# Transposing the normalised tiles of the conv and of the second MLP by DMA

## The chip, the cores and the metric

The kernel runs on all 8 cores of one Trainium2 chip. The metric is the device time in microseconds (us) of the slowest core, as a median of several runs. The cores work on separate tokens and don't exchange data.

## The reference

A streaming encoder trunk of two layers: a pooling mixer with an MLP, then a gated depthwise-convolution mixer with an MLP. There is an RMSNorm before every sub-layer and one at the end. D_MODEL is 1024, D_FF 4096; there are 16384 prompt tokens, 16 meta tokens and 32 x 64 sample tokens.

```python
def conv_mixer(h, hist, w_conv_in, conv_w, w_conv_out):
    z = h @ w_conv_in
    b, c, v = jnp.split(z, 3, axis=-1)
    u = c * v
    uf = jnp.concatenate([hist.astype(u.dtype), u], axis=1)
    y = conv_w[0] * uf[:, 0:L]
    for k in range(1, CONV_WIDTH):
        y = y + conv_w[k] * uf[:, k:k + L]
    return (b * y) @ w_conv_out, uf[:, -(CONV_WIDTH - 1):]

def sqrelu_mlp(h, w_up, w_down):
    a = jax.nn.relu(h @ w_up)
    return (a * a) @ w_down

for i in range(DEPTH):
    h = rmsnorm(x, norm_mix[i])
    dx = pool_mixer(h, ...) if i % 2 == 0 else conv_mixer(h, ...)
    x = x + dx
    x = x + sqrelu_mlp(rmsnorm(x, norm_mlp[i]), w_up[i], w_down[i])
y = rmsnorm(x, norm_final)
```

## The kernel before

Each core keeps its 2306 tokens in SBUF for the whole run, as X: 18 tiles of 128 tokens by 1024 (16 of the prompt, tiles 16 and 17 of the samples) and a halo tile (number 18) of two tokens. The matmuls want the normalised tokens with the model dimension on the partitions, so there is a second tensor hT (128 x 8 x 2306, bf16), which is filled three times: for the first MLP (ni = 1), for the conv (ni = 2) and for the second MLP (ni = 3).

To fill hT for one tile takes two steps. "norm": ScalarE forms the sum of squares and 1/rms (L663 to L670), and GpSimd multiplies the tile by it into one of three bf16 buffers hb (L905). "turn": TensorE transposes the eight 128 x 128 blocks of hb into one PSUM bank by matmuls with an identity (L587), and VectorE copies the bank to hT (L815). GpSimd may write hb again when TensorE has done the "turn" of the tile that was in it.

The weights don't fit, so the work goes in chunks: 8 for the first MLP (512 of the 4096 hidden units each), 4 for the conv (256 of the 1024 channels each), 8 for the second MLP. Each chunk has two weight buffers in turn. SyncE (SP) loads eight f32 pieces of 512 KB per chunk into two staging buffers, and GpSimd converts them to bf16 (L941, L944, L950, L954); SP issues the load of a piece when the piece before last is converted (L981). Within a chunk there are five groups of tokens: the samples with the halo, and then four groups of four tiles. A group's "up" (4 steps of 8 matmuls, L599) or "cin" (2 steps of 24, L625) is interleaved with the "down" (L611) or "cout" (L636) of the group before it. VectorE adds the result of "down" and "cout" to X (L832).

All engines walk through one list of steps, made by plan(), each taking what is its own: the order in every queue is the order of this list. A tile's "norm" is put in soon after the last addition to it in the chunk before, and its "turn" five or more slots later. So the tiles for the conv are normalised and turned while the last chunk of the first MLP ends and the conv begins (about 580 to 660 us), and those for the second MLP while the conv ends and the MLP begins (about 848 to 919 us). The eight PSUM banks are handed out in one ring in the order of the list: "fills" says how many banks a step takes and which engine empties each, and a step waits until the bank eight places back is empty. Counts computes from the list to which value each semaphore must have risen.

Of the kernel before, what the change touches and what calls it, by code (L numbers as in the profile page):

```python
# [12 lines left out]
D = 1024  # L13
DFF = 4096

HALO = 18
# [2 lines left out]
COL = [128 * t for t in range(18)] + [2304]  # L19
XROW = [32 + 128 * t for t in range(18)] + [0]  # L20
NTOK = 2336
NHT = 2306
SAMPLE = 4
GRP = [[0, 1, 2, 3], [4, 5, 6, 7], [8, 9, 10, 11], [12, 13, 14, 15], [16, 17]]
GRP += [[2 * k, 2 * k + 1] for k in range(8)]
# [3 lines left out]
NHB = 3  # L29
# [57 lines left out]


def plan():

# [158 lines left out]
def fills(s):  # L251

    kind = s[0]
    if kind == "pool_band":
        return "DA"
    if kind in ("pool_mix", "conv_state_out"):
        return "DD"
    if kind in ("turn", "up", "down", "cout", "conv_state_in"):
        return "D"
    if kind == "cin":  # L260
        return "ADD"
    return ""


def raises(s):

    kind = s[0]
    f = fills(s)
    r = {"pe": len(f), "dv": f.count("D"), "av": f.count("A")}
    if kind == "pool_h":  # L270
        r["r0"] = 1
        r["h0"] = 2 if s[1] == 15 else 1
        r["h0c"] = 1 if s[1] in (16, 17) else 0
    elif kind == "norm":
        r["rn"] = r["hb"] = 1
    elif kind == "up":
        r["relu"] = 1
    elif kind == "cin":
        r["yy"], r["ys"] = 1, 2
        r["uu"] = 3 if ITS[s[1]][1] == SAMPLE else 1  # L280
    elif kind == "piece":
        r["w"] = 1
    elif kind == "final":
        r["rf"] = 1
        r["fin_p" if final_on_pool(s[1]) else "fin_d"] = 1
    return r
# [6 lines left out]
class Counts:  # L293


    def __init__(self, seq):
        names = "pe dv av r0 h0 h0c rn hb relu uu yy ys w rf fin_p fin_d".split()
        n = dict.fromkeys(names, 0)
        self.before = []
        self.index = {}  # L300
        for i, s in enumerate(seq):
            assert s not in self.index, s
            self.index[s] = i
            self.before.append(dict(n))
            for k, v in raises(s).items():
                n[k] += v
        self.total = n
# [6 lines left out]
def build_program():  # L314
# [111 lines left out]

    in_x = [sem(f"in_x{t}") for t in range(NTILE)]
    in_stage = [sem(f"in_stage{s}") for s in range(2)]
    in_first = [sem(f"in_first{k}") for k in range(8)]
    in_gb0, in_bands, in_bands_s, in_gcols, in_ident, in_wpool, in_spool, in_sconv, in_conv, in_gfin = (  # L430
        sem("in_gb0"), sem("in_bands"), sem("in_bands_s"), sem("in_gcols"), sem("in_ident"), sem("in_wpool"),
# [12 lines left out]
    for i, s in enumerate(seq):  # L444
        if s[0] == "pool_mix":
            added[s[1]] = due("dv", s, 2)
        elif s[0] in ("down", "cout"):
            added[s[2]] = due("dv", s)
        elif s[0] in ("norm", "final"):
            x_added[s] = added[s[1]]  # L450
            hb_turned[s] = last_turn.get(s[-1])
        elif s[0] == "turn":
            last_turn[s[3]] = due("pe", s)
        if s[0] in ("up", "cin", "down", "cout"):
            ci = ITS[s[1]][0]
            it_after[s[1]] = chunk_all[ci] = C.before[i]["pe"] + raises(s)["pe"]
            if s[0] in ("up", "cin"):
                chunk_first[ci] = it_after[s[1]]
# [17 lines left out]
    def w_cout_of(slot):  # L476
        return W[slot][:, 6144:8192].rearrange("p (a f) -> p a f", a=2)

    def ht_ready(it):

        ci, g = ITS[it]
        kind, l, q = CHUNKS[ci]
        ni = 2 if kind == "conv" else (1 if l == 0 else 3)
        return max(due("dv", turn_step[(t, ni)]) for t in GRP[g] + ([HALO] if g == SAMPLE and ni < 3 else []))

    def conv_view(g, ap):
        return ap.rearrange("p (s c) -> p s c", s=4) if g == SAMPLE else ap
# [24 lines left out]
    def program_pe(e):  # L512
# [9 lines left out]
        for i, s in enumerate(seq):  # L522
# [35 lines left out]
            elif kind == "pool_mix":  # L558
# [9 lines left out]
                for half in range(2):  # L568
# [6 lines left out]
                                          dTs[n % 2][:, 2 * g + cb, 0:ROWS[t]],  # L575
                                          wp[:, g, cb, :], start=cb == 0, stop=cb == 1)
                    mm.then_inc(pe_ps, 1)
            elif kind == "turn":
                t, ni, b = s[1:]
                R = ROWS[t]  # L580
                if s == turn_step[(0, 1)]:
# [8 lines left out]
            elif kind == "up":  # L590
                it, fb = s[1:]
                ci, g = ITS[it]
                c0, n = COL[GRP[g][0]], width(it)
                if fb == 0:
                    e.wait_ge(dve_ps, ht_ready(it))
                    e.wait_ge(pool_w, due("w", ("piece", ci, 3)))
                wait_bank(kp)
                for d in range(8):
                    mm = e.matmul(bank(kp)[:, 0:n], w_up_of(ci % 2)[:, d, fb * 128:(fb + 1) * 128],  # L599
                                  hT[:, d, c0:c0 + n], start=d == 0, stop=d == 7)  # L600
                mm.then_inc(pe_ps, 1)
            elif kind == "down":
                it, t, dh = s[1:]
                ci, g = ITS[it]
                R = ROWS[t]
                off = COL[t] - COL[GRP[g][0]]
                e.wait_ge(dve_ps, due("dv", ("up", it, 3)))
                e.wait_ge(pool_w, due("w", ("piece", ci, 7)))
                wait_bank(kp)
                for fb in range(4):  # L610
                    mm = e.matmul(bank(kp)[0:R, :], aT[it % 2][:, fb, off:off + R],  # L611
                                  w_down_of(ci % 2)[:, fb, dh * 512:(dh + 1) * 512], start=fb == 0, stop=fb == 3)
                mm.then_inc(pe_ps, 1)
            elif kind == "cin":
                it, jj = s[1:]
                ci, g = ITS[it]
                c0 = COL[GRP[g][0]]
                if jj == 0:
                    e.wait_ge(dve_ps, ht_ready(it))
                    e.wait_ge(pool_w, due("w", ("piece", ci, 5)))  # L620
                for x, sec in enumerate((2, 1, 0)):
                    n = width(it) if sec else 128 * len(GRP[g])
                    wait_bank(kp + x)
                    for d in range(8):
                        mm = e.matmul(bank(kp + x)[:, 0:n], w_cin_of(ci % 2)[:, sec, d, jj * 128:(jj + 1) * 128],  # L625
                                      hT[:, d, c0:c0 + n], start=d == 0, stop=d == 7)
                    mm.then_inc(pe_ps, 1)
            elif kind == "cout":
                it, t, dh = s[1:]
                ci, g = ITS[it]  # L630
                off = COL[t] - COL[GRP[g][0]]
                e.wait_ge(dve_ps, due("dv", ("cin", it, 1), 2))
                e.wait_ge(pool_w, due("w", ("piece", ci, 7)))
                wait_bank(kp)
                for jj in range(2):
                    mm = e.matmul(bank(kp), gT[it % 2][:, jj, off:off + 128],  # L636
                                  w_cout_of(ci % 2)[:, jj, dh * 512:(dh + 1) * 512], start=jj == 0, stop=jj == 1)
                mm.then_inc(pe_ps, 1)
            elif kind == "conv_state_in":
                e.wait_ge(in_conv, 32)  # L640
                e.wait_ge(in_sconv, 16)
                wait_bank(kp)
                for j in range(8):
                    mm = e.transpose(out=bank(kp)[:, j * 8:(j + 1) * 8], in_=yo[0][0:8, j * 128:(j + 1) * 128],
                                     identity=identf[0:8, 0:8])
                mm.then_inc(pe_ps, 1)
            elif kind == "conv_state_out":
                e.wait_ge(act_u, C.total["uu"])
                for half in range(2):
                    wait_bank(kp + half)  # L650
                    for j4 in range(4):
                        j = 4 * half + j4
                        mm = e.transpose(out=bank(kp + half)[0:10, j4 * 128:(j4 + 1) * 128],
                                         in_=nconvT[:, j * 10:(j + 1) * 10], identity=identf)
                    mm.then_inc(pe_ps, 1)
# [104 lines left out]
    def program_dve(e):  # L760
        e.memset(epsb, EPS).then_inc(dve_set, 1)
        e.memset(hsf, 0.0).then_inc(dve_set, 1)
        for i, s in enumerate(seq):
# [41 lines left out]
            elif kind == "pool_mix":  # L805
                t = s[1]
                R = ROWS[t]
                for dh in range(2):
                    e.wait_ge(pe_ps, kp + dh + 1)
                    x = X[0:R, t, dh * 512:(dh + 1) * 512]  # L810
                    e.tensor_tensor(out=x, in0=bank(kp + dh)[0:R, :], in1=x, op=ALU.add).then_inc(dve_ps, 1)  # L811
            elif kind == "turn":
                t = s[1]
                e.wait_ge(pe_ps, kp + 1)
                e.tensor_copy(out=hT[:, :, COL[t]:COL[t] + ROWS[t]],  # L815
# [69 lines left out]
    def program_pool(e):  # L885
        n_half = 0
        for i, s in enumerate(seq):
# [10 lines left out]
            elif kind == "norm":  # L898
                t, ni, b = s[1:]
                R = ROWS[t]  # L900
                col = stat_col(t, ni)
                if hb_turned[s] is not None:
                    e.wait_ge(pe_ps, hb_turned[s])
                e.wait_ge(act_rn, C.before[i]["rn"] + 1)
                e.tensor_scalar(out=hb[b][0:R, :], in0=X[0:R, t, :], scalar1=rs[0:R, col:col + 1], scalar2=1.0,  # L905
                                op0=ALU.mult, op1=ALU.mult).then_inc(pool_hb, 1)
# [51 lines left out]
    def program_sp(e):  # L958
# [5 lines left out]
        for i, s in enumerate(seq):  # L964
# [9 lines left out]
            elif kind == "piece":  # L974
# [14 lines left out]
                elif piece < 6:  # L989
                    sec, half = piece // 2, piece % 2  # L990
                    c0 = sec * 1024 + q * 256
                    e.dma_start(out=st.rearrange("p (a f) -> p a f", a=4),
                                in_=w_cin[4 * half * 128:(4 * half + 4) * 128, c0:c0 + 256]
                                .rearrange("(a p) f -> p a f", p=128)).then_inc(landed, 16)
                else:
                    r0 = q * 256 + (piece - 6) * 128
                    e.dma_start(out=st, in_=w_cout[r0:r0 + 128, :]).then_inc(landed, 16)
            elif kind == "conv_state_in":
                e.wait_ge(out_npool, 80)
                e.wait_ge(dve_ps, due("dv", turn_step[(HALO, 1)]))  # L1000
# [148 lines left out]
```

## Time and profile before

The median of three runs is 1406.08 us (1405.61 to 1407.31).

| | value |
|---|---|
| profiled execution: time | 1410.02 us |
| profiled execution: span of the slowest core (core 7) | 1408.4 us (cores 1401.4 to 1408.4) |
| TensorE matmuls busy | 1340.5 us, 95% |
| VectorE busy | 869.4 us, 62% |
| ScalarE busy | 394.1 us, 28% |
| GpSimd busy | 302.3 us, 21% |
| DMA traffic | 108.40 MB, mean 77 GB/s |

The rows further down are from the profile of one execution, on its slowest core. PE is TensorE, DVE VectorE, ACT ScalarE, POOL GpSimd, SPq the instruction queue of SyncE. L587 is line 587 of the kernel before. A group is all instructions of one line, engine and shape, with its busy time, the mean of one, and the idle time of the engine ahead of them with what released it.

### The profile page before, as it was taken

What the parts mean: (1) busy time and instruction counts of PE and PEld (TensorE: products, weight loads), DVE (VectorE), ACT (ScalarE), POOL (GpSimd) and SP (SyncE); (2) the same over time, 40 slices, a digit from 0 to 9 for tenths busy, and PEclk for the clock granted to TensorE, in tenths of its full rate; (3) what the DMA queues carried; (4) which work ended last, traced back from release to release, by engine and by line L of the source; (5) the groups of instructions that cost most, each with busy time, mean ns of one, the idle gap of its engine ahead of it and who ended that gap; (6) DMA issues with size and microseconds to landing.
All of it is one profiled execution on the core that took longest, in us unless ns stands there. A gap on an engine that the chain in (4) does not pass through costs nothing.

```text
span 1408.4 us, 24614 instructions; the slowest of 8 cores (1401.4 to 1408.4 us)
## 1 busy us (share of the span) xinstructions
PE 1340.5 (95%) x7344; PEld 683.2 (49%) x7344; DVE 869.4 (62%) x1414; ACT 394.1 (28%) x883; POOL 302.3 (21%) x377
## 2 busy tenths in 40 slices
PE   2699789999999999999999999999999999999997
PEld 2556545444444444454545444544444444444464
DVE  3567655555555555567777777755555555555576
ACT  4555421111111111454222224611111111111155
POOL 1621014020202012334223013512011020201023
PEclk9899999999999999999999999999999999999999
DMA  8450005230304031212222111113031130302024
GB/s 276 161 192 2 10 1 179 61 97 24 120 1 120 17 104 45 77 31 76 76 76 77 44 61 61 62 60 120 18 103 61 61 104 17 120 2 90 1 106 165
DMA packets 48444, 108.40 MB, mean 77 GB/s; under 512 B 3849, under 2 KB 17417, under 8 KB 48322
## 3 DMA queue, kind: packets, MB, share of 16 engines
q1 hardware_dynamic: 45532, 96.96, 21.6%
q10 hardware_dynamic: 2790, 9.88, 2.0%
q8 instruction: 69, 1.13, 0.3%
q14 instruction: 53, 0.43, 0.1%
HBM read 97.04 MB, written 9.79 MB: 76 GB/s over the span
## 4 chain that ended last, share of the span: by engine, by line
PE 89%; DVE 3%; ACT 3%; issue 2%; DMA 2%; POOL 1%; ACTq 0%; DVEq 0%; SPq 0%; POOLq 0%
PE ps L611 35%; PE ps L599 35%; PE ps L625 12%; PE ps L636 4%; ACT junk L663 2%; DMA psbb<-psb 2%; PE ps L587 1%; PE ps L574 1%; DVE X L832 1%; POOL hb L905 1%; POOL W L941 0%; ACT sd L666 0%; POOL hT L893 0%; DMA stage<-w_up 0%; DVE hT L815 0%
## 5 line engine op out<-in xcount | busy, mean ns | idle before, releaser
L611 PE MATMUL ps<-W,aT 128*128 128x512 bf16 x2368 | 572.2, 380 | 0.6 <-DVE aT L825 0.5
L599 PE MATMUL ps<-hT,W 128*128 128x512 bf16 (+2 forms) x2816 | 562.1, 342 | 8.9 <-DVE hT L815 8.7
L832 DVE TENSOR_TENSOR X<-ps,X 128x512 f32<-128x512 f32 (+1 forms) x736 | 480.1, 682 | 12.6 <-PE ps L611 12.2
L825 DVE TENSOR_TENSOR aT<-ps,r 128x512 bf16<-128x512 f32 (+2 forms) x352 | 209.0, 594 | 407.9 <-ACT r L717 403.8
L717 ACT ACTIVATE r<-ps 128x512 f32<-128x512 f32 (+2 forms) x352 | 182.3, 520 | 781.2 <-PE ps L599 750.0
L599 PEld LDWEIGHTS ps<-hT,W 128*128 128x128 bf16 x2816 | 274.1, 98 | 259.9 <-issue 16.1
L611 PEld LDWEIGHTS ps<-W,aT 128*128 128x128 bf16 x2368 | 228.1, 97 | 255.7 <-issue 7.7
L625 PE MATMUL ps<-hT,W 128*128 128x512 bf16 (+2 forms) x960 | 195.1, 359 | 2.4 <-DVE gT L862 2.4
L941 POOL TENSOR_SCALAR W<-stage,gcolsb 128x512 bf16<-128x512 f32 x120 | 82.2, 701 | 507.7 <-PE ps L599 419.4
L625 PEld LDWEIGHTS ps<-hT,W 128*128 128x128 bf16 x960 | 93.0, 97 | 99.1 <-issue 6.4
L905 POOL TENSOR_SCALAR hb<-X,rs 128x1024 bf16<-128x1024 f32 (+1 forms) x56 | 62.8, 1121 | 241.5 <-ACT rs L670 222.5
L663 ACT ACTIVATE junk<-X 128x1024 bf16<-128x1024 f32 (+2 forms) x93 | 97.4, 1047 | 22.5 <-DVE X L811 9.1
L944 POOL TENSOR_SCALAR W<-stage 128x1024 bf16<-128x1024 f32 x60 | 62.4, 1043 | 97.0 <-DMA stage<-w_down 48.7
L950 POOL TENSOR_SCALAR W<-stage,gcolsb 128x256 bf16<-128x256 f32 x96 | 49.2, 531 | 118.8 <-PE ps L625 58.1
L636 PE MATMUL ps<-W,gT 128*128 128x512 bf16 x288 | 70.8, 379 | 0.0
L587 PE MATMUL ps<-identb,hb 128*128 128x128 bf16 (+1 forms) x448 | 34.4, 220 | 22.6 <-POOL hb L905 20.9
L854 DVE SCALAR_TENSOR_TENSOR yb<-u,cwb,yb 128x512 f32<-128x512 f32 (+1 forms) x40 | 29.3, 734 | 37.8 <-ACT yb L743 37.8
L743 ACT ACTIVATE yb<-u,cwb 128x512 f32<-128x512 f32 (+1 forms) x40 | 27.2, 679 | 82.8 <-DVE u L849 82.8
L587 PEld LDWEIGHTS ps<-identb,hb 128*128 128x128 bf16 (+1 forms) x448 | 28.8, 99 | 37.6 <-issue 29.2
L636 PEld LDWEIGHTS ps<-W,gT 128*128 128x128 bf16 x288 | 27.2, 97 | 29.6 <-issue 2.1
L815 DVE COPY hT<-ps 128x1024 bf16<-128x1024 bf16 (+1 forms) x56 | 37.1, 663 | 6.5 <-PE ps L587 6.5
L849 DVE TENSOR_TENSOR u<-ps,v_sb 128x512 f32<-128x512 f32 (+1 forms) x40 | 25.3, 633 | 14.5 <-PE ps L625 7.9
(59 smaller groups left out, 395.1 us busy)
## 6 DMA issues: line engine op xcount, KB each, us to landing
stage<-w_up SPq DMA_DIRECT2D x60, 512.0 KB, 4.1
stage<-w_down SPq DMA_DIRECT2D x60, 512.0 KB, 4.1
stage<-w_cin SPq DMA_DIRECT2D x24, 512.0 KB, 4.1
X<-xin ACTq DMA_DIRECT2D x18, 512.0 KB, 6.5
y<-yo SPq DMA_DIRECT2D x18, 512.0 KB, 2.7
stage<-w_cout SPq DMA_DIRECT2D x8, 512.0 KB, 4.0
X<-w_up SPq DMA_DIRECT2D x4, 512.0 KB, 25.0
X<-w_down SPq DMA_DIRECT2D x4, 512.0 KB, 18.6
```

The costliest lines, as they stand in the source:

```text
L587: mm = e.transpose(out=to[:, d, 0:R], in_=hb[b][0:R, d * 128:(d + 1) * 128], identity=ident[0:R, 0:R])
L599: mm = e.matmul(bank(kp)[:, 0:n], w_up_of(ci % 2)[:, d, fb * 128:(fb + 1) * 128], hT[:, d, c0:c0 + n], start=d == 0, stop=d == 7)
L611: mm = e.matmul(bank(kp)[0:R, :], aT[it % 2][:, fb, off:off + R], w_down_of(ci % 2)[:, fb, dh * 512:(dh + 1) * 512], start=fb == 0, stop=f ...
L625: mm = e.matmul(bank(kp + x)[:, 0:n], w_cin_of(ci % 2)[:, sec, d, jj * 128:(jj + 1) * 128], hT[:, d, c0:c0 + n], start=d == 0, stop=d == 7)
L636: mm = e.matmul(bank(kp), gT[it % 2][:, jj, off:off + 128], w_cout_of(ci % 2)[:, jj, dh * 512:(dh + 1) * 512], start=jj == 0, stop=jj == 1)
L663: e.activation(out=junk[0:rows, :], in_=X[0:rows, t, :], func=AF.Square, accum_out=ss[0:rows, col:col + 1]).then_inc(act_st, 1)
L717: e.activation(out=r_sb[kr % 2][:, 0:n], in_=bank(kp)[:, 0:n], func=AF.Relu).then_inc(act_relu, 1)
L825: e.tensor_tensor(out=aT[it % 2][:, fb, 0:n], in0=bank(kp)[:, 0:n], in1=r_sb[kr % 2][:, 0:n], op=ALU.mult).then_inc(dve_ps, 1)
L832: e.tensor_tensor(out=x, in0=bank(kp)[0:R, :], in1=x, op=ALU.add).then_inc(dve_ps, 1)
L905: e.tensor_scalar(out=hb[b][0:R, :], in0=X[0:R, t, :], scalar1=rs[0:R, col:col + 1], scalar2=1.0, op0=ALU.mult, op1=ALU.mult).then_inc(poo ...
L941: op = e.tensor_scalar(out=w_up_of(ci % 2)[:, 2 * piece + a, :], in0=st[:, a * 512:(a + 1) * 512], scalar1=gcols[:, c:c + 1], scalar2=1.0, ...
L944: op = e.tensor_scalar(out=w_down_of(ci % 2)[:, piece - 4, :], in0=st, scalar1=1.0, scalar2=1.0, op0=ALU.mult, op1=ALU.mult)
```

## The change

For ni = 2 and ni = 3 the "turn" step is no longer TensorE's and VectorE's. SP waits until GpSimd has written hb and issues one transposing DMA from hb into hT's columns of the tile, which raises a semaphore that belongs to the hb buffer. The step takes no PSUM bank. TensorE waits for these semaphores, one wait per tile of the group, ahead of each group's "up" or "cin"; GpSimd waits for the same semaphore before it overwrites the buffer. For ni = 1 everything stays. The halo tile is transposed as 16 rows, so hT has 14 more columns. The list of steps and its order are the same.

```diff
-NHT = 2306
+NHT = 2320
...
-    if kind in ("turn", "up", "down", "cout", "conv_state_in"):
+    if kind == "turn":
+        return "D" if s[2] == 1 else ""
+    if kind in ("up", "down", "cout", "conv_state_in"):
         return "D"
...
+    elif kind == "turn" and s[2] > 1:
+        r[f"ht{s[3]}"] = 1
...
+    in_ht = [sem(f"in_ht{b}") for b in range(NHB)]
...
-    def ht_ready(it):
+    def wait_turned(e, s):
+
+        if s[2] == 1:
+            e.wait_ge(dve_ps, due("dv", s))
+        else:
+            e.wait_ge(in_ht[s[3]], 16 * due(f"ht{s[3]}", s))
+
+    def wait_ht(e, it):
 
         ci, g = ITS[it]
         kind, l, q = CHUNKS[ci]
         ni = 2 if kind == "conv" else (1 if l == 0 else 3)
-        return max(due("dv", turn_step[(t, ni)]) for t in GRP[g] + ([HALO] if g == SAMPLE and ni < 3 else []))
+        for t in GRP[g] + ([HALO] if g == SAMPLE and ni < 3 else []):
+            wait_turned(e, turn_step[(t, ni)])
...
-            elif kind == "turn":
+            elif kind == "turn" and s[2] == 1:
                 t, ni, b = s[1:]
                 R = ROWS[t]
...
-                    e.wait_ge(dve_ps, ht_ready(it))
+                    wait_ht(e, it)
...
-                if hb_turned[s] is not None:
-                    e.wait_ge(pe_ps, hb_turned[s])
+                old = hb_turned[s]
+                if old is not None and old[2] == 1:
+                    e.wait_ge(pe_ps, due("pe", old))
+                elif old is not None:
+                    wait_turned(e, old)
...
+            elif kind == "turn" and s[2] > 1:
+                t, ni, b = s[1:]
+                R = max(ROWS[t], 16)
+                e.wait_ge(pool_hb, due("hb", ("norm", t, ni, b)))
+                e.dma_start_transpose(out=hT[:, :, COL[t]:COL[t] + R], in_=hb[b][0:R, :]).then_inc(in_ht[b], 16)
```

## Rows read from the trace of the kernel before

**Rows 1.** The page, part 1: busy us (share of the span) xinstructions.
```profile
PE 1340.5 (95%) x7344; PEld 683.2 (49%) x7344; DVE 869.4 (62%) x1414; ACT 394.1 (28%) x883; POOL 302.3 (21%) x377
```
**Rows 2.** The page, part 4: shares of the chain that ended last.
```profile
PE 89%; DVE 3%; ACT 3%; issue 2%; DMA 2%; POOL 1%; ACTq 0%; DVEq 0%; SPq 0%; POOLq 0%
```
**Rows 3.** Groups by line: out<-in, count | busy us, mean ns | idle before, releaser.
```profile
L905 POOL TENSOR_SCALAR hb<-X,rs 128x1024 bf16<-128x1024 f32 (+1 forms) x56 | 62.8, 1121 | 241.5 <-ACT rs L670 222.5 <-PE ps L625 11.8 <-PE ps L574 4.4
L815 DVE COPY hT<-ps 128x1024 bf16<-128x1024 bf16 (+1 forms) x56 | 37.1, 663 | 6.5 <-PE ps L587 6.5
L587 PE MATMUL ps<-identb,hb 128*128 128x128 bf16 (+1 forms) x448 | 34.4, 220 | 22.6 <-POOL hb L905 20.9 <-DVE X L811 1.4 <-DVE aT L825 0.2
```
**Rows 4.** Windows, L587 alone: length, PE busy (count), PEld, clock, DMA share, GB/s.
```profile
560.00:690.00 130.00, 11.32 (x152) 9.80 (x152) 1.00 0.20 62
850.00:930.00 80.00, 10.95 (x144) 9.15 (x144) 0.98 0.25 80
```
**Rows 5.** Timeline of 868 to 902 us: start, us, instruction [idle before <-releaser].
```profile
869.02 0.61 PE L587 MATMUL ps<-identb,hb 128*128 128x128 bf16 x8 [0.64 <-POOL hb L905]
...
872.02 7.03 PE L625 MATMUL ps<-hT,W 128*128 128x512 bf16 x24 [2.39 <-DVE gT L862]
...
894.08 0.61 PE L587 MATMUL ps<-identb,hb 128*128 128x128 bf16 x8 [0.54 <-POOL hb L905]
...
900.26 0.61 PE L587 MATMUL ps<-identb,hb 128*128 128x128 bf16 x8 [0.87 <-POOL hb L905]
```
**Rows 6.** Windows, all engines: PE, PEld, DVE, ACT, POOL busy (count), clock, DMA share.
```profile
866.00:872.00 6.00, 2.92 (x24) 1.40 (x23) 3.02 (x5) 2.99 (x8) 2.77 (x3) 1.00 0.26 87
872.00:878.00 6.00, 5.98 (x20) 2.39 (x21) 4.49 (x8) 1.49 (x5) 2.13 (x2) 0.72 0.22 71
```
**Rows 7.** Timeline of TensorE, 588 to 602 us: two "turn" steps and what follows.
```profile
589.18 0.35 PE L587 MATMUL ps<-identb,hb 2*128 2x2 bf16 x8
589.46 1.90 PE L611 MATMUL ps<-W,aT 128*128 128x512 bf16 x8
...
598.11 0.61 PE L587 MATMUL ps<-identb,hb 128*128 128x128 bf16 x8
598.55 1.89 PE L599 MATMUL ps<-hT,W 128*128 128x512 bf16 x8
```
**Rows 8.** Timeline of TensorE: first steps of the last groups and of a chunk.
```profile
678.75 5.34 PE L625 MATMUL ps<-hT,W 128*128 128x512 bf16 x24
...
939.63 1.89 PE L611 MATMUL ps<-W,aT 128*128 128x512 bf16 x8
941.36 1.89 PE L599 MATMUL ps<-hT,W 128*128 128x512 bf16 x8
...
955.17 1.04 PE L599 MATMUL ps<-hT,W 128*128 128x256 bf16 x8
```
**Rows 9.** DMA issues: engine, count, KB each, median us from issue to landing.
```profile
stage<-w_up SPq DMA_DIRECT2D x60, 512.0 KB, 4.1
...
npool<-h0f ACTq DMA_DIRECT2D x5, 60.0 KB, 1.8
```
**Rows 10.** DMA queues in 0 to 30 us: packets, MB, share of 16 engines.
```profile
q1 hardware_dynamic: 2734, 4.28, 49.8%
q10 hardware_dynamic: 1048, 3.78, 37.8%
```
**Rows 11.** The same over the whole span.
```profile
q1 hardware_dynamic: 45532, 96.96, 21.6%
```
**Rows 12.** Timeline of GpSimd: the first norms of the stretches, a late weight piece.
```profile
580.57 1.12 POOL L905 TENSOR_SCALAR hb<-X,rs 128x1024 bf16<-128x1024 f32 x1 [14.24 <-ACT rs L670]
...
863.83 1.12 POOL L905 TENSOR_SCALAR hb<-X,rs 128x1024 bf16<-128x1024 f32 x1 [11.15 <-PE ps L625]
...
922.25 1.04 POOL L944 TENSOR_SCALAR W<-stage 128x1024 bf16<-128x1024 f32 x1 [0.81 <-DMA stage<-w_down]
```

More of the change, by code:

```diff
@@ L296, in __init__ @@
     def __init__(self, seq):
-        names = "pe dv av r0 h0 h0c rn hb relu uu yy ys w rf fin_p fin_d".split()
+        names = "pe dv av r0 h0 h0c rn hb relu uu yy ys w rf fin_p fin_d ht0 ht1 ht2".split()
         n = dict.fromkeys(names, 0)
@@ L452, in build_program @@
         elif s[0] == "turn":
-            last_turn[s[3]] = due("pe", s)
+            last_turn[s[3]] = s
         if s[0] in ("up", "cin", "down", "cout"):
@@ L618, in program_pe @@
                 if jj == 0:
-                    e.wait_ge(dve_ps, ht_ready(it))
+                    wait_ht(e, it)
                     e.wait_ge(pool_w, due("w", ("piece", ci, 5)))
@@ L811, in program_dve @@
                     e.tensor_tensor(out=x, in0=bank(kp + dh)[0:R, :], in1=x, op=ALU.add).then_inc(dve_ps, 1)
-            elif kind == "turn":
+            elif kind == "turn" and s[2] == 1:
                 t = s[1]
```

## The prediction

> **What bounds the kernel now.** I read the page first. TensorE's matmuls are busy 95% of the span and VectorE 62% [rows 1], and the chain that ended last is 89% TensorE, 3% VectorE [rows 2]. So the end is set by TensorE's own queue, and an edit is worth what it takes from that queue. The groups by line then give the three steps of a transpose: eight identity matmuls per tile at L587, one copy out of PSUM at L815, and ahead of them the normalised tile at L905 on GpSimd [rows 3]. There are 56 such tiles (19 for the first MLP, 19 for the conv, 18 for the second MLP). The windows over L587 alone show that the 37 that change lie in two stretches: 19 in 560 to 690 us, 18 in 850 to 930 us [rows 4]. In the first stretch TensorE is never idle in a row of its timeline. In the second it stands still four times for half a microsecond or more: 0.64, 2.39, 0.54 and 0.87 us [rows 5], and after the longest of these its granted clock is 0.72 over 6 us [rows 6].
>
> **What is removed.** (a) TensorE: eight transposes start at 598.11 and the next matmul at 598.55, and the same distance recurs at the others (0.44 or 0.45), so a full tile costs 0.445 us of TensorE's queue; the halo tile of 2 rows costs 589.46 - 589.18 = 0.28 [rows 7]. 36 x 0.445 + 0.28 = 16.3 us, all on the bound. (b) VectorE: 37 copies of 0.663 us, 24.5 us in all [rows 3]. VectorE isn't the bound in the first stretch, so this is worth nothing there; in the second it helps what follows. (c) A PSUM bank per transpose. The eight banks are handed out in one ring. Before the first conv matmuls of the stretch's fourth group there are 3 banks of the previous "cin", 4 of "cout" and 3 of transposes; counted back by eight, the new step's first bank is the third of the previous "cin", which the gT multiply empties. That is the 2.39 us wait for gT at 872.02 [rows 5]. Without transposes the first bank counted back is one of an older "cout", and the gT bank falls due only after the three sections, 5.2 us later. I expect this wait to go. (d) TensorE's in-order wait for hb: three waits of 0.64, 0.54 and 0.87 us [rows 5]. TensorE now needs the tile at its consumer only. (e) The clock: the 24 matmuls after the stall took 7.03 us against 5.34 for the same 24 at 678.75 [rows 5, 8], 1.7 us, while the granted clock was 0.72 over 872 to 878 [rows 6], thus partly at the lower level of 1.2 GHz instead of 2.4, after an engine that had been busy only 2.92 of 6 us. Without the stall I count it as returned. Together 0.64 + 2.39 + 0.54 + 0.87 + 1.7 = 6.1 us. I keep 0.6 us back for what may remain of it, since the conv chain through ScalarE stays as it is.
>
> Sum: 16.3 + 6.1 - 0.6 = 21.8 us, 8.3 before 690 us and 13.5 in the second stretch. The profiled execution has a span of 1408.4 us and a time of 1410.0; the median of the runs is 1406.1, 0.3% less. I subtract the sum from the median: 1384.3, called 1384.
>
> **What is added: 37 transposing DMAs on SP's queue.** Nothing in the trace of before transposes by DMA, so the price is a bound. Let T be the time from one tile to the next when they follow closely, and 1.8 us what the last needs to land (the small npool store's landing time [rows 9]). Packet prices: in the first 30 us queue q1 moved 2734 packets of 1.57 KB in 49.8% of 16 engines, 0.498 x 480 / 2734 = 87 ns each; q10 1048 packets of 3.6 KB, 173 ns each [rows 10]. A line through both is 21.5 ns + 42 ns per KB; over the whole run q1's 45532 packets of 2.13 KB come to 107 ns [rows 11], and the line gives 111. A tile is 128 rows of 2 KB. Whole rows: 8 packets per engine, 0.84 us. Pieces of 256 bytes (a row of one 128x128 block): 64 per engine x 32 ns = 2.0 us. In runs of 32 bytes, the shortest that I allow for: 512 per engine x 23 ns = 11.7 us. I take 2.0 us: the weight loads, twice the bytes, land in 4.1 us as they are [rows 9], and of the three cases the middle one is nearest to it. SP computes nothing, so the issues themselves hold up only what stands behind them there.
>
> The Trainium skill has a rule on either side of this. "Advanced Engine Details and Errata", X-Bar Transpose, says that these DMAs run as fast as ordinary ones; by that T would be an estimate of about 1 us and the sum is as above. "VectorE: DVE Perf Modes", The three transpose paths, lists 1309 ns for one 128x128 block by DMA; eight in a row would be an estimate of 10.5 us a tile, a rival below. No row here decides between them.
>
> **What has to be in time.** SP's queue: each transpose waits there for its hb, and the weight loads behind it wait too. The last weight tile loaded through the second stretch is converted at 922.25 and its chunk starts at 955.17 [rows 8, 12]: 32 us of cover, against a few us of waiting for a norm. GpSimd: its norm now waits for the DMA of the tile three before, instead of TensorE's transpose; with T = 2 and 1.8 to land that is past before it is needed again, since 19 norms share 97 us, 5.1 us each, and three tiles are in turn. Price if the cover is gone: one for one on TensorE. TensorE waits for one semaphore per tile instead of one count, about 156 more waits in all; the "up" step at 941.36, with three waits ahead of it, starts 1.73 us after its predecessor, as long as that one's eight matmuls take [rows 8], so I cost these at nothing.
>
> The consumers: the first normalised tile is ready at 581.69, the last group's conv starts at 678.75, 97.1 us for 19 tiles; in the second stretch tile 0 is ready at 864.95 and the last group's up starts at 941.36, 76.4 us for 16 tiles [rows 8, 12]. The gain stands while the queue ends before the earlier starts of the new kernel: 19 T + 1.8 < 97.1 - 8.3, T < 4.6; and 16 T + 1.8 < 76.4 - 13.5, T < 3.8. With T = 2.0 both hold twice over.
>
> **The rivals.** 1. Slower: the transposes are limited by small writes, and TensorE waits for hT. A stretch then changes by its queue's length less its window: 19 T + 1.8 - 97.1 and 16 T + 1.8 - 76.4. The sum is zero at T = 4.9 us; from there every us of T costs 35. At T = 6.8 it is +34 + 34, time 1474; at 11.7 it is +127 + 113, time 1646. For it: a transpose has to break its rows up on one side, the price of a packet falls with size only to some 21 ns, and no row shows a packet under 1 KB by itself. Against: nothing in the rows says that both sides are cut that fine. By the 10.5 us from the page of the Trainium skill named above the time would be an estimate of about 1600 us. 2. No change or a small gain: T between 3.8 and 5, where the second stretch's stall returns as a wait for the last group; times 1384 to 1409. 3. Only TensorE's own 16.3 us come back, because ScalarE's chain makes TensorE wait elsewhere in the second stretch: 1390. It is inside the forecast's own range. 4. The change doesn't do what it says, a transfer of single elements: 8192 packets of 21 ns per engine, 176 us a tile, thousands of us. The diff calls the transposing form, so I give it almost nothing.
>
> **Chances.** Forecast with rival 3: 0.62, own range 1379 to 1392. Small gain: 0.04. Within 0.2%, which is about what a measurement of this kernel can tell from no change: 0.05. Slower with T from 5 to 6.8: 0.11. Slower beyond that: 0.18. So faster 0.66, same 0.05, slower 0.29. For 8 in 10 the range reaches up to T = 6.8, 1475, and down to 1379 (all 22.4 us of the sum and a few us of VectorE's relief in the second stretch).
>
> **What would show it.** In the changed profile: 152 matmuls at L587 instead of 448 (19 tiles), 19 copies at L815; an hT group from SP with 37 issues and a time to landing near 4 us; TensorE without a wait over 0.5 us in 860 to 902 us and a granted clock of 1.00 there; norms at about the same distance from each other. The forecast is wrong if the landing time grows from tile to tile within a group (the queue is the bound), if TensorE shows idle time ahead of L599 or L625 released by a DMA, or if the norms at L905 come to be released by the DMA instead of by ScalarE.

## The result, and the profile after

The changed kernel takes 1392.99 us (median) against 1406.69 us before: ratio 0.9901, 95% interval 0.9881 to 0.9920. It is faster by 13.7 us where 22 were forecast. A second comparison gave 0.9895 (0.9877 to 0.9913). The ratios, here and below, compare only executions in which the cores of both dies were granted the same clock.

The page of the changed kernel (slowest core now core 5; line numbers have moved: L587 is L601, L815 is L829, L905 is L922, L599 is L613, L625 is L639, L636 is L650, L644 is L658) answers to [rows 1, 2]:

```profile
span 1391.3 us, 24212 instructions; the slowest of 8 cores (1385.2 to 1391.3 us)
...
PE 1323.0 (95%) x7048; PEld 671.3 (48%) x7048; DVE 848.3 (61%) x1377; ACT 394.1 (28%) x883; POOL 302.3 (22%) x377
...
PE 89%; ACT 2%; DVE 2%; issue 2%; DMA 2%; POOL 2%; ACTq 0%; SPq 0%; DVEq 0%; POOLq 0%
```

TensorE has 296 matmuls fewer (37 x 8) and is busy 17.5 us less, yet its share of the span is still 95%: it is the bound as before. The groups by line answer to [rows 3]:

```profile
L829 DVE COPY hT<-ps 128x1024 bf16<-128x1024 bf16 (+1 forms) x19 | 12.5, 657 | 7.4 <-PE ps L601 7.4
...
L601 PE MATMUL ps<-identb,hb 128*128 128x128 bf16 (+1 forms) x152 | 11.7, 220 | 19.5 <-POOL hb L922 15.8 <-DVE X L825 3.7
```

Only the first MLP's 19 tiles are left on TensorE and VectorE. The DMA part of the profile, of the whole span (queue: packets, MB, share of 16 engines; issues: count, median us to landing), answers to [rows 9, 11]:

```profile
q1 hardware_dynamic: 83596, 106.44, 25.9%
...
hT<-hb SPq DMA_TRANSPOSE x37, 3.1
```

38064 packets more than before for 36 full tiles and the halo's 16 rows (an eighth of a tile) are 1054 for a full tile. 9.48 MB more in 38064 packets are 249 bytes each, so the transposes move in pieces of 256 bytes, 1024 of them and some small ones. Their engine time is 0.259 x 16 x 1391.3 - 0.216 x 16 x 1408.4 = 898 us, 24 ns a packet, 1.5 us per tile over 16 engines. This difference of two whole spans is rough: the same kernel's second profile has a share of 26.4%, which gives 27 ns. A stretch of a later run (598.7 to 631.5 us of the one with every transpose doubled) holds practically nothing but 14 transposes, and there it is 0.667 x 16 x 32.8 / 14799 = 24 ns again:

```profile
q1 hardware_dynamic: 14799, 3.68, 66.7%
```

Before, TensorE's waits between 560 and 1100 us were the four in [rows 5] and one of 0.18 us. Now the timeline of TensorE shows two in that time, of 2.54 and 3.19 us (start, us, instruction [idle before <-releaser]):

```profile
616.27 0.99 PE L658 MATMUL ps<-identfb,yo 8*128 8x8 f32 x8 [2.54 <-DMA yo<-sconv]
617.19 5.33 PE L639 MATMUL ps<-hT,W 128*128 128x258 bf16 x24
...
871.66 1.89 PE L650 MATMUL ps<-W,gT 128*128 128x512 bf16 x8
...
877.62 1.02 PE L650 MATMUL ps<-W,gT 128*128 128x512 bf16 x4 [3.19 <-DVE gT L876]
878.48 1.80 PE L613 MATMUL ps<-hT,W 128*128 128x256 bf16 x8
880.07 1.91 PE L650 MATMUL ps<-W,gT 128*128 128x512 bf16 x4
881.77 1.15 PE L613 MATMUL ps<-hT,W 128*128 128x256 bf16 x8
```

The windows of the changed kernel over these places (length, busy PE, PEld, DVE, ACT, POOL, granted clock, DMA share, GB/s) answer to [rows 6]:

```profile
610.00:616.00 6.00, 3.73 (x18) 1.47 (x15) 3.12 (x6) 1.38 (x5) 1.12 (x1) 0.98 0.59 117
616.00:622.00 6.00, 5.73 (x31) 4.33 (x32) 0.72 (x3) 0.83 (x3) 1.84 (x4) 0.50 0.71 240
879.00:882.00 3.00, 3.00 (x12) 1.52 (x11) 3.00 (x7) 2.62 (x8) 2.72 (x4) 0.50 0.90 230
```

The first wait is for the state of the conv (eight rows), which TensorE transposes ahead of the conv's first matmuls. The state's load now stands on SP behind eleven transposes; it is issued at 613.70, TensorE is there at 613.73:

```profile
591.60 21.93 SPq L1019 DMA_TRANSPOSE hT<-hb  x8
613.70 0.47 SPq L1023 DMA_DIRECT2D yo<-sconv  x1
```

Its price is 2.54 us of idle time and more behind it. For six us TensorE ran at a granted clock of 0.50, which is 1.2 GHz. The 24 matmuls took until 622.31, 5.12 us, against 2.64 us for the same 24 before (623.09 to 625.73), and the eight small transposes 0.92 against 0.60. Together 5.3 us. On the other cores of this profile the wait is 2.5 to 3.9 us.

The second wait is that of the first "cout" of the conv's last group, which reads gT: 3.19 us of idle time, and three steps behind it, partly at a granted clock of 0.50, that last 1.59, 1.70 and 1.00 us instead of 0.87 at full clock, 1.7 us. Together 4.9 us. On the other cores the wait is 3.2 to 3.7 us.

The two profiles can also be laid side by side, since TensorE's 6896 matmuls other than the transposes of all 56 tiles are the same in both and in the same order. Counted from 0, number 1200 starts at 237.64 us before and at 233.68 after, number 2800 at 565.55 and 561.57, number 4000 at 817.10 and 810.24, number 4800 at 993.20 and 976.07, and the distance of 17.13 us stays to the last. 4.0 us of it arise before 240 us, where nothing was changed; three other pairs of cores give -0.7 to 1.5 us there. The first stretch gives 2.9 us (8.3 - 5.3 = 3.0 by the rows; 2.2 to 4.1 in the other pairs), the second 10.3 (8.0 + 6.1 - 4.9 = 9.2 by the rows; 9.3 to 10.6 in the others). From 240 us on the change costs and gives nothing outside the two stretches.

### The profile page after: what moved, and what is told of

Same layout as the page of the kernel before. It is cut to its first block, busy times and chain, and to the rows that moved or that the text cites. A ratio compares the mean times of both kernels' runs of the same rounds, so it can differ in the third digit from the quotient of the medians.

```text
span 1391.3 us, 24212 instructions; the slowest of 8 cores (1385.2 to 1391.3 us)
## 1 busy us (share of the span) xinstructions
PE 1323.0 (95%) x7048; PEld 671.3 (48%) x7048; DVE 848.3 (61%) x1377; ACT 394.1 (28%) x883; POOL 302.3 (22%) x377
## 4 chain that ended last, share of the span: by engine, by line
PE 89%; ACT 2%; DVE 2%; issue 2%; DMA 2%; POOL 2%; ACTq 0%; SPq 0%; DVEq 0%; POOLq 0%
PE ps L613 35%; PE ps L625 35%; PE ps L639 13%; PE ps L650 4%; DMA psbb<-psb 2%; ACT junk L677 2%; DVE X L846 1%; POOL hb L922 1%; PE ps L588 1%; PE ps L601 0%; POOL W L958 0%; ACT sd L680 0%; POOL hT L907 0%; DVE X L825 0%; DVE wp_p L807 0%
## 5 line engine op out<-in xcount | busy, mean ns | idle before, releaser
L625 PE MATMUL ps<-W,aT 128*128 128x512 bf16 x2368 | 571.8, 381 | 0.6 <-DVE aT L839 0.5
L613 PE MATMUL ps<-hT,W 128*128 128x512 bf16 (+2 forms) x2816 | 560.3, 342 | 8.5 <-DVE hT L829 8.1
L846 DVE TENSOR_TENSOR X<-ps,X 128x512 f32<-128x512 f32 (+1 forms) x736 | 478.9, 683 | 12.2 <-PE ps L625 12.1
L613 PEld LDWEIGHTS ps<-hT,W 128*128 128x128 bf16 x2816 | 275.3, 98 | 258.5 <-issue 15.0
L625 PEld LDWEIGHTS ps<-W,aT 128*128 128x128 bf16 x2368 | 230.2, 98 | 256.9 <-issue 8.3
L639 PE MATMUL ps<-hT,W 128*128 128x512 bf16 (+2 forms) x960 | 195.9, 361 | 0.1
L639 PEld LDWEIGHTS ps<-hT,W 128*128 128x128 bf16 x960 | 94.8, 99 | 96.2 <-issue 1.4
L922 POOL TENSOR_SCALAR hb<-X,rs 128x1024 bf16<-128x1024 f32 (+1 forms) x56 | 62.7, 1121 | 202.2 <-ACT rs L684 197.1
L650 PE MATMUL ps<-W,gT 128*128 128x512 bf16 x288 | 70.4, 382 | 3.2 <-DVE gT L876 3.2
L868 DVE SCALAR_TENSOR_TENSOR yb<-u,cwb,yb 128x512 f32<-128x512 f32 (+1 forms) x40 | 29.1, 727 | 37.8 <-ACT yb L757 37.8
L650 PEld LDWEIGHTS ps<-W,gT 128*128 128x128 bf16 x288 | 28.0, 98 | 36.6 <-issue 6.2
L748 ACT COPY v_sb<-ps 128x512 f32<-128x512 f32 (+1 forms) x40 | 21.8, 544 | 38.7 <-PE ps L639 36.6
L871 DVE SCALAR_TENSOR_TENSOR yb<-u,cwb,yb 128x512 f32<-128x512 f32 (+1 forms) x40 | 29.7, 742 | 4.5 <-DVE yb L868 0.5
L588 PE MATMUL ps<-wp_p,dTs 128*128 128x256 bf16 (+1 forms) x136 | 20.3, 300 | 11.6 <-DVE wp_p L807 11.6
```

The costliest lines, as they stand in the source:

```text
L650: mm = e.matmul(bank(kp), gT[it % 2][:, jj, off:off + 128], w_cout_of(ci % 2)[:, jj, dh * 512:(dh + 1) * 512], start=jj == 0, stop=jj == 1)
L846: e.tensor_tensor(out=x, in0=bank(kp)[0:R, :], in1=x, op=ALU.add).then_inc(dve_ps, 1)
```

## The experiments

Theory A: the missing 8 us are these two waits. The first is SP's order, the second a chain through VectorE and ScalarE, late for TensorE now that it has less to do. Theory B: the transposing DMAs slow the rest of the core, or the 156 added waits do.

**The conv state loaded first.** In the changed kernel, SP issues the two loads of the conv state step ahead of the first conv tile's transpose.

```diff
+                if (t, ni) == (16, 2):
+                    e.wait_ge(out_npool, 80)
+                    e.wait_ge(dve_ps, due("dv", turn_step[(HALO, 1)]))
+                    e.dma_start(out=yo[0][0:8, :], in_=sconv).then_inc(in_sconv, 16)
+                    e.dma_start(out=gfin, in_=gfin_d).then_inc(in_gfin, 16)
...
-            elif kind == "conv_state_in":
...
```

> The changed kernel with one move: the loads of the conv state and of the final scale stand on SP ahead of the first transpose of the conv's tiles instead of behind the eleventh. Theory A (what is missing against the forecast is two waits of TensorE: 2.5 us for the conv state, whose load is issued only after the transposes queued ahead of it on SP, plus about 2.6 us at a granted clock of 0.5 behind it; and 3.2 us for gT at the first cout of the conv's last group, plus about 1.5 us of clock): the first wait goes, 5 us less than the change, about 1388 us, ratio to before 0.9865; the gT wait stays. Theory B (the transposing DMAs slow the rest of the core by contention, or the 156 added waits cost TensorE its time): the wait goes but the time stays near 1393, ratio 0.990.

Ratio 0.9856 (0.9840 to 0.9872), 1386.63 us. The changed kernel's ratios are 0.9901 and 0.9895, so the move is worth 5.5 to 6.3 us by the middle values, as A has it. TensorE has one wait left between 560 and 1100 us:

```profile
871.67 1.49 PE L650 MATMUL ps<-W,gT 128*128 128x512 bf16 x4 [3.17 <-DVE gT L876]
```

B falls with it as the cause of what was missing: 20 of the 22 us forecast are there, with all 37 DMAs and all waits in place. Eight matmuls of 512 columns still start 1.73 us apart.

**The changed kernel again.** No edit. It is the second comparison named above.

> The changed kernel once more, beside the next run on the same chip, so that the price of the late conv state is read from one chip: ratio to before 0.990, and 5 us (2.5 of wait, 2.6 of clock) to 6 us more than the first experiment's kernel had (0.9856).

Ratio 0.9895 (0.9877 to 0.9913), 1393.39 us. Its slowest core shows the same two waits, at 3.7 us each:

```profile
PE ps L650 <- DVE gT L876: 3.7, 1, 3.7
PE ps L658 <- DMA yo<-sconv: 3.7, 1, 3.7
```

**Each half alone.** A predicate says which tiles go by DMA.

```diff
+def by_dma(s):
+    return s[2] == 2
...
-            elif kind == "turn" and s[2] > 1:
+            elif kind == "turn" and by_dma(s):
```

> Only the conv's 19 tiles are transposed by DMA; the second MLP's go through TensorE as before. Theory A: the first stretch gives 8.3 us of transposes and takes 5.1 for the late conv state, so 3.2 us less than before, ratio 0.998; the second stretch shows the stalls of the kernel before. Theory B: the missing 8 us are spread over both stretches, so half of the 14 us gained, ratio 0.995, and the stretches hold longer matmul steps than 1.73 us per eight.

> Only the second MLP's 18 tiles are transposed by DMA. Theory A: 8.0 us of transposes and the old stalls of 6.1 us go, 3.2 us of gT wait and 1.5 us of clock come, so 9 to 11 us less than before, ratio 0.9925 to 0.9935, and no wait for the conv state. Theory B: half of the 14 us gained, ratio 0.995.

The conv alone (`s[2] == 2`): ratio 0.9995 (0.9985 to 1.0004), no gain that can be told. In its profile TensorE waits 3.9 us for the state and keeps the old gT wait of 2.4 us:

```profile
PE ps L662 <- DMA yo<-sconv: 3.9, 1, 3.9
PE ps L643 <- DVE gT L880: 2.4, 1, 2.4
```

The second MLP alone (`s[2] == 3`): 0.9928 (0.9914 to 0.9942), 10 us, and no wait for the state. The halves sum to 0.9923 against 0.990 for both, within the intervals' reach. So nearly all of the change's gain came from its second half; most of the first half's 8.3 us were given back by one late load of 32 KB (in this profile 3.9 us of wait and 2.3 us of slow clock behind it).

**Two up steps ahead of the first cout.** On top of the first experiment.

```diff
     out = []
+    if a[0][0] == "up" and b and b[0][0] == "cout":
+        return [a[0], a[1], *b[0:3], a[2], *b[3:6], a[3], *b[6:]]
     for k, step in enumerate(a):
```

> The first experiment's kernel and one more edit in the list of steps: between the conv's last group and the second MLP's first, TensorE does two up steps ahead of the first cout instead of one, so that gT has 1.0 us more. Theory A with the wait as plain latency of the chain u, yb, yb, gT: the wait shrinks from 3.2 us by about 1.0 plus what the ring of banks allows, so 1 to 2.5 us less than the first experiment, about 1386 us, ratio 0.985 to 0.986. If the gT wait is made by the transposing DMAs it stays at 3.2 us and the time at that of the first experiment.

The wait for gT is 2.3 us instead of 3.2, as expected. The ratio is 0.9864 (0.9850 to 0.9878), which can't be told from the first experiment: the slowest core sets it, and how long a core's TensorE waits in the first 221 us differs by more than this effect (49.1 to 54.6 us over the eight cores of this profile, the slowest being the one with 54.6). The mean span of all eight cores is calmer, and there the gain shows: 1382.3 us against 1383.4, 1.1 us for 0.9 us of wait (all means stand in the table below).

**No norm between the last group's cin steps.** On top of the first experiment.

```diff
+        if step[0] == "cin" and ITS[step[1]] == (11, 3):
+            count["hold"] = step[2] == 0
...
-        if to_norm and len(to_turn) < NHB and n % 2 == 0:
+        if to_norm and len(to_turn) < NHB and n % 2 == 0 and not count.get("hold"):
```

> The first experiment's kernel, and no norm is put between the two cin steps of the conv's last group; the norms there go behind the second one. Theory A, refined: the gT wait of 3.2 us is ScalarE's order. It has three norms of 1.73 us each queued between the two cin steps, so it copies v to v_sb about 4 us after TensorE has finished it, and u, yb and gT follow. Without them gT is ready before the first cout that reads it: the wait of 3.2 us goes, and the clock stays at 1.00 behind it, 3 to 5 us less than the first experiment, about 1382 to 1384 us, ratio 0.982 to 0.984. Rival: the transposing DMAs make the wait (they keep the DMA engines' share at 0.7 to 1.0 there); then it stays at 3.2 us and the ratio at 0.9856.

Ratio 0.9878 (0.9865 to 0.9891): by the middle value slower than the first experiment by 3 us, by the mean spans by 1.2, and in no way faster. My refinement was half right. v_sb was copied at 863.36, right behind TensorE, but u waited until 867.00, since VectorE had four additions to X queued ahead of it:

```profile
863.36 0.59 ACT L750 COPY v_sb<-ps 128x512 f32<-128x512 f32 x1 [1.16 <-PE ps L641]
864.00 0.69 DVE L878 TENSOR_TENSOR gT<-ps,yb 128x512 bf16<-128x512 f32 x1
864.61 2.48 DVE L848 TENSOR_TENSOR X<-ps,X 128x512 f32<-128x512 f32 x4
...
867.00 0.68 DVE L865 TENSOR_TENSOR u<-ps,v_sb 128x512 f32<-128x512 f32 x1
...
871.43 1.02 PE L652 MATMUL ps<-W,gT 128*128 128x512 bf16 x4 [2.11 <-DVE gT L878]
...
883.09 1.70 PE L627 MATMUL ps<-W,aT 128*128 128x512 bf16 x4 [2.37 <-DVE aT L841]
```

So gT came 2.1 us late instead of 3.2, and the norms held back stood in front of a relu on ScalarE and made TensorE wait 2.4 us for aT.

**Four tiles back on TensorE.** On top of the first experiment, tiles 4 to 7 of the second MLP are transposed by TensorE (`return s[2] == 2 or (s[2] == 3 and s[1] not in (4, 5, 6, 7))`).

> The first experiment's kernel with tiles 4 to 7 of the second MLP transposed by TensorE and VectorE again. Theory A: three of these four stand ahead of the first cout that waits for gT, so 1.3 us of TensorE's work stands where 1.3 us of the wait stood, and the fourth costs 0.4; time equal to the first experiment within 1 us, ratio 0.985 to 0.987, gT wait near 1.9 us. If transposes on TensorE cost their full price there, it is 1.8 us slower, ratio 0.987.

Ratio 0.9871 (0.9858 to 0.9885), intervals overlapping with the first experiment's. By the mean spans it is 1.2 us slower, less than the 1.8 us that four transposes cost TensorE. The wait for gT is 2.5 us, and it now stands ahead of an "up" step:

```profile
865.72 0.61 PE L605 MATMUL ps<-identb,hb 128*128 128x128 bf16 x8
...
871.45 1.42 PE L617 MATMUL ps<-hT,W 128*128 128x256 bf16 x8 [2.51 <-DVE gT L880]
```

Three transposes fill 1.3 us of the wait, but they take three banks of the ring as well, so the "up" step of 0.87 us that had run ahead of the wait now stands behind it, for its bank is the one that the gT multiply empties. What is left of the gain is 0.45 us, as the time shows. And gT is no earlier for it: the wait ends 5.7 us after the last "cin" step (865.72), against 5.9 us in the first experiment. So the transposes that were taken away are not the main reason for this wait.

**Every transpose twice.** On top of the first experiment, each DMA is done, waited for and done again.

```diff
+                e.wait_ge(in_ht[b], 16 * due(f"ht{b}", s))
+                e.dma_start_transpose(out=hT[:, :, COL[t]:COL[t] + R], in_=hb[b][0:R, :]).then_inc(in_ht[b], 16)
```

> The first experiment's kernel with every transposing DMA done twice, one after the other with a wait for the first to land, so that a tile holds SP for about 3.2 + 1.2 = 4.4 us. By the prediction's rule (a stretch keeps its gain while the queue ends before the window of the last group; 19 tiles in 97.1 us, 16 in 76.4) the first stretch keeps all of its 8.3 us (19 x 4.4 + 3.2 - 97.1 = -10.3), the second keeps 16 x 4.4 + 3.2 - 76.4 = -2.8 of its 13: about 10 us slower than the first experiment, 1397 us, ratio 0.993. If weights or norms behind the transposes matter more than the queue itself, it is slower than 1407.

Ratio 1.0209 (1.0191 to 1.0227): 50 us over the first experiment, where the rule of the prediction gave 10. TensorE waits at five groups:

```profile
662.74 7.63 PE L639 MATMUL ps<-hT,W 128*128 128x512 bf16 x24 [9.98 <-DMA hT<-hb]
...
919.88 3.57 PE L613 MATMUL ps<-hT,W 128*128 128x512 bf16 x8 [5.78 <-DMA hT<-hb]
...
966.57 3.57 PE L613 MATMUL ps<-hT,W 128*128 128x512 bf16 x8 [7.71 <-DMA hT<-hb]
```

With the other two (7.20 us at 686.20 and 6.98 us at 942.56) that is 37.7 us of waits, and behind each the matmuls run slow (7.6 and 7.8 us for 5.3, three times 3.6 for 1.9), 9.8 us more. GpSimd's timeline says why a hold of SP for 4.5 us per tile did so much:

```profile
620.42 1.12 POOL L922 TENSOR_SCALAR hb<-X,rs 128x1024 bf16<-128x1024 f32 x1 [4.48 <-DMA hT<-hb]
636.64 1.84 POOL L967 TENSOR_SCALAR W<-stage,gcolsb 128x256 bf16<-128x256 f32 x4 [15.10 <-DMA stage<-w_cin]
```

The load of a weight piece stands on SP behind the transposes; GpSimd, in order, waits 15.1 us to convert it, and the norms behind it wait too; then SP has nothing to transpose. The two queues hold each other up. That this is what made 10 us into 50 is read from the timelines; no run takes the weight loads out of the queue.

**The first MLP's tiles by DMA as well.** On top of the kernel with the norms held back.

```diff
+def by_dma(s):
+    return True
...
+                if ni == 1 and t in (16, 17):
+                    e.wait_ge(pe_ps, due("pe", ("pool_mix", 17), 2))
```

> The kernel of the run before, and the first MLP's 19 tiles are transposed by DMA too; tiles 16 and 17 also wait until TensorE has read the weights that lie in their columns of hT. In the first 200 us TensorE waits 15.9 us for hb and 8.3 us for the copy to hT. If those waits are TensorE's order in the queue, up to 8.5 us of transposes and some of the 24 us go: ratio 0.965 to 0.978. If the tiles arrive late because of ScalarE and of the loads of x, the wait only moves to the up steps, now with 3 us of landing time more and behind SP's weight loads: ratio 0.980 to 0.990.

Ratio 1.0097 (1.0074 to 1.0121), slower than the kernel before and outside both expectations. In the first 221 us TensorE waits for hT from DMA four times, 34.5 us in all, and at 36 us once for a weight:

```profile
PE ps L619 <- DMA hT<-hb: 34.5, 4, 15.7
PE ps L619 <- POOL W L964: 15.6, 1, 15.6
```

All of TensorE's waits in this time come to 81 us a core in the mean, against 51 in the kernel without this edit; the loss is 27 us by the mean spans. In SP's queue the loads of weight pieces stand behind the transposes here too (a first transpose is issued at 33.45 us, the next two weight loads at 34.82), and hence the wait for a weight. The wait that the edit adds for tiles 16 and 17 stands in the same queue, and no run separates it. Where tiles are needed as soon as they are normalised, the landing and SP's queue are on the path.

**The end of the conv spread out.** On top of the first experiment: the hold and the two up steps from above, in the last group two couts instead of four between the cin steps, and the second MLP's norms every third slot.

```diff
+    if a[0][0] == "cin" and ITS[a[0][1]] == (11, 3):
+        return [a[0], *b[0:2], a[1], *b[2:]]
...
-        if to_norm and len(to_turn) < NHB and n % 2 == 0:
+        if to_norm and len(to_turn) < NHB and n % (3 if to_norm[0][1] == 3 else 2) == 0 and not count.get("hold"):
```

> The first experiment's kernel with the end of the conv put in another order. In its last group two couts instead of four stand between the cin steps, and no norm; two up steps precede the first cout; from the second MLP's norms on, one norm in three slots instead of one in two. Where the norms were only held back, VectorE put four additions to X ahead of u, so gT came 2.1 us late, and the relus of the up steps then stood behind the norms on ScalarE (2.4 us). Here two additions stand ahead of u and the norms are spread: the gT wait should be under 1 us and no aT wait appear, 3 to 5 us less than the first experiment, ratio 0.982 to 0.984. If the norms that come later are late for their groups, TensorE waits for hT instead, and the ratio is 0.986 or more.

Ratio 0.9832 (0.9816 to 0.9848), 1383.27 us, the best of all: 24 us under the kernel before and 3.4 us under the first experiment (the intervals just touch; by the mean spans it is 4.3 us). Between 560 and 1100 us one wait of 0.31 us is left:

```profile
867.79 1.03 PE L619 MATMUL ps<-hT,W 128*128 128x256 bf16 x8 [0.31 <-DVE gT L882]
```

Laid beside the kernel before as above (core 5 of each), the first stretch gives 8.5 us and the second 14.9, where the prediction's terms are 8.3 and 14.1.

**All runs by the mean span of the eight cores,** over the executions that the ratios use. The kernel before has 1402.1 to 1402.3 us beside each of them.

| kernel | mean span, us |
|---|---|
| changed | 1389.0, again 1388.7 |
| conv alone | 1401.1 |
| second MLP alone | 1392.1 |
| state loaded first | 1383.4 |
| and two up steps first | 1382.3 |
| and no norm between the last cin steps | 1384.5 |
| and four tiles back on TensorE | 1384.6 |
| and the end of the conv spread out | 1379.1 |
| and every transpose twice | 1431.3 |
| no norm between the last cin steps, first MLP by DMA too | 1411.3 |

## Why the prediction was right and where it was wrong

The direction and the kind were right: TensorE's queue is the bound, 37 transposes came out of it, and the DMAs that took their place are cheap. The time is 9 us above the value. It lies within the wide range (1379 to 1475) and a microsecond outside the forecast's own (1379 to 1392), where the small gain of rival 2 stands, but not by rival 2's cause: no group of tiles came late. Point by point:

- Removed, (a): 16.3 us. With both new waits gone the kernel is 24 us faster, so this and the old stalls together did come back in full. No run shows another price on TensorE of more than a microsecond or so.
- (c) and (d), the old waits: gone from where they stood. The ring of banks was rightly read: no "cin" waits for gT any more, the experiment with the conv alone, which keeps the second stretch on TensorE, keeps that wait of 2.4 us, and four tiles back on TensorE bring back a wait for gT's bank.
- (e) and the 0.6 us kept back: this failed. "I keep 0.6 us back for what may remain of it, since the conv chain through ScalarE stays as it is" was too little by 4.3 us. The wait for gT moved from the "cin" step to the first "cout" that reads gT, and cost 4.9 us there. Rival 3 said just this, that ScalarE's chain makes TensorE wait elsewhere in the second stretch, and it was left inside the forecast without a price. The last "cin" step ends at 886.24 before and at 871.66 after. Around it stand, before:

```profile
884.26 0.58 ACT L734 COPY v_sb<-ps 128x512 f32<-128x512 f32 x1
...
886.24 0.61 PE L587 MATMUL ps<-identb,hb 128*128 128x128 bf16 x8
...
888.41 0.69 DVE L862 TENSOR_TENSOR gT<-ps,yb 128x512 bf16<-128x512 f32 x1
...
890.18 0.59 PE L636 MATMUL ps<-W,gT 128*128 128x512 bf16 x2
```

  and after, with TensorE at the "cout" from 874.43 on and waiting until 877.62:

```profile
872.42 0.59 ACT L748 COPY v_sb<-ps 128x512 f32<-128x512 f32 x1
...
876.57 0.69 DVE L876 TENSOR_TENSOR gT<-ps,yb 128x512 bf16<-128x512 f32 x1
```

  Three transposes stood between the last "cin" and that "cout", 1.3 us of TensorE's work. The larger part is that gT itself is later by 2.7 us, counted from the end of "cin": its multiply starts 2.2 us behind it before and 4.9 us after. The chain is no slower, since from v_sb to gT it takes 4.15 us in both, with the DMA engines idle before (share 0.00 over 884 to 889) and busy after (0.83 over 872.4 to 877.3). It starts later: ScalarE has three norms queued ahead of the copy to v_sb in both kernels, and they begin 2.0 us ahead of the last "cin" step before (879.06 and 881.06) and 0.7 us behind its start after (867.22 and 866.48). Before, TensorE's own stall and the slow "cin" behind it had given ScalarE that time. So the old stall was the same chain's lateness at an earlier place. This last link is read from the rows. The runs that change the order show the rest: without the norms v_sb is copied at once but u waits for VectorE, and with both spread out the wait is gone, all DMAs still in place.
- Added, SP's queue: this failed too. "What has to be in time" named the weight loads behind the transposes, with 32 us of cover, and stopped there. Behind the eleventh transpose stood also the conv state's load, with no cover: before, it had run ahead of its step by some 37 us (issued at 585.8, read at 622.5), since SP had nothing to wait for in between. 5.3 us, shown by the first experiment.
- T was taken as 2.0 us and measured 1.5 us on the DMA engines, 1.2 us on SP; the landing was taken as 1.8 us and measured 3.1. The middle of the three cases, pieces of 256 bytes, was the true one: 1054 packets a tile at 24 ns, where the line through the packets gave 32 ns. The packets of 32 bytes, and with them the slow rival, did not occur.
- The sum with what was measured: 16.3 + 6.1 - 5.3 - 4.9 = 12.2 us, and 13.7 were measured (13.2 between the two profiles, in the two stretches alone). Of the difference about 1 us lies in the second stretch, and its cause stays open. VectorE's relief from its copies there, which the prediction named but left out of the sum, is a candidate that no run tests.
- The rival with T from 3.8 to 5 was priced by a rule that sees the transposes only. The doubled transposes (4.5 us a tile) show it too mild by 40 us: weight loads in the same queue, and norms behind their conversions, belong in it.
- The 156 added waits cost nothing that can be seen, as said: they go on to the last group of the second MLP, and from matmul number 4800 on the distance between the two kernels stays at 17.13 us.
- Of the signs it named, 152 matmuls, 19 copies, 37 issues and norms still released by ScalarE came out. "TensorE without a wait over 0.5 us in 860 to 902 us and a granted clock of 1.00 there" did not (3.19 us, 0.50 over 879 to 882).

By the Trainium skill, "VectorE: DVE Perf Modes", The three transpose paths, eight blocks in a row would be an estimate of 10.5 us a tile. The trace doesn't agree: in the 21.93 us of SP's row in the first section SP issued eight tiles, waiting for norms in between, and the median landing of all 37 is 3.1 us. "Advanced Engine Details and Errata", X-Bar Transpose, in the Trainium skill, has these transfers at about the speed of plain ones. Here they are near half of it: 9.48 MB in 898 / 16 = 56 us are 169 GB/s while the engines were at it, and the ordinary traffic of the kernel before, 96.96 MB in 304 us, 319 GB/s.

## What to carry to other kernels

When a step moves to a queue, list everything behind it in that queue, not only the large or frequent loads: a transfer of 32 KB that is needed once cost a quarter of what the change could give. When a stall of the engine that sets the pace goes away, ask whether its cause has gone too. Here the chain behind it was as long as ever, and the stall moved to the next step that reads the chain's end. And count more than the wait itself: the waits of 2.4 to 3.9 us here cost 1.7 to 2.8 us more in the steps right behind them, which ran partly at half the clock.

## What the runs showed of the hardware

A transposing DMA of one 128 x 1024 bf16 tile holds SP 1.2 us per issue, against 0.34 to 0.52 us for an ordinary load of 512 KB, and lands in 2.8 to 5.2 us. It moves in some 1050 packets, nearly all of 256 bytes, at 24 ns each. A wait of 2.5 us on TensorE was followed by six us at a granted clock of 0.50, so that its price was 5.3 us. Waits of 6 to 10 us were followed by 1.7 to 2.5 us more in the matmuls right behind each.
